# Latent attention by pairs: the weighted values of an old couple ahead of the turns of the last unit's probabilities

## The chip, the cores and the metric

The kernel runs on one core of one Trainium2 chip. The metric is the device time of one launch in microseconds (us). Before the change it is 3948.91 us, the median of 3 runs (3945.37 to 3950.83). A core has five engines with an instruction stream each: TensorE (PE, matrix products; PEld is its weight load), VectorE (DVE), ScalarE (ACT), GpSimd (POOL) and SyncE (SP, which starts transfers). They work in the order of their own streams and meet through semaphores.

## The reference, cut to what matters

The program is a two-layer backbone for 1024 latent tokens and 256 context tokens. In each layer three groups of heads work on parts of one projection; the change touches the third, multi-head latent attention with 8 heads:

```python
def block_softmax_attention(q, k, v):
    ...
    def one_block(qi):                                   # 128 queries
        s = jnp.einsum('bqhd,bkhd->bhqk', qi, k, preferred_element_type=jnp.float32)
        p = jax.nn.softmax(s, axis=-1).astype(v.dtype)
        return jnp.einsum('bhqk,bkhd->bqhd', p, v)
```

Queries and keys are 96 wide (64 plus 32 rotary columns), values 64. A latent query block reads all 1280 keys (latent and context). In the first layer the 256 context tokens have queries too, which read only the 256 context keys; in the second layer they have none.

## The kernel before, in words

All matrix products are float32 of full accuracy, as sums of products of rounded high and low parts ("three_pass", L150 to L154: three matrix products for one).

`phase_latent` (L1557) works through **units**. A unit is one head and one block of 128 queries, in the order pair of heads, head, block: 80 units in the first layer (per head 8 latent and 2 context blocks, so 20 per pair of heads), 64 in the second (8 per head, 16 per pair). Two units that follow one another form a **couple**, whose values are weighted together. A unit goes through these stations, and it takes several steps of the loop to get through them:

1. *Scores* (`score`, TensorE): the products of queries and keys into PSUM banks 0 to 2, in two parts (512 and 768 keys); a context unit has one part of 256. There is room for one unit's scores only, so that each part waits until ScalarE has taken the exponentials of the unit before (`exped`).
2. *Maximum* (`maximum`, VectorE, L1923 and L1927) and *exponentials* (`exp`, ScalarE, L1757).
3. *Turns* (`turn_probs`, TensorE, L2031): transposes of the probabilities in blocks of 128x128, ten for a latent unit in three parts of 4, 4 and 2, two for a context unit. Each part goes into one of four banks in a ring, which the products of the next pair's queries, keys and values ("makes", `make`) share. `bank_free` waits until VectorE or ScalarE has emptied the bank that is used again.
4. *High and low parts* of the turned probabilities (`probs_hi`, ScalarE, L1767; `probs_lo`, VectorE, L1943), which empty the bank.
5. *Weighted values* (`weigh`, TensorE, L2051): for a couple ten blocks of keys with two products each into bank 7, in two halves in two steps, half 0 in an even step and half 1 in an odd one. After half 1 four small products spread the inverted sums (L2059). A couple of context units has two blocks, one for each half.
6. *Out* (`out`, ScalarE, L1775 to L1777): three copies take the couple's result out of bank 7. `norm` (GpSimd, L1856 and L1859) scales it into its place.

Bank 7 holds one couple only. So half 0 of couple m waits for the copies of couple m-1: `pe.wait_ge(out_moved.sem, out_moved[m - 1])`.

Every engine has the loop over steps j written out in an order of its own. In step j TensorE has, in this order:

- the first part of the scores of unit j
- the third part of the turns of unit j-2
- the second part of the scores of unit j
- the first two parts of the turns of unit j-1
- half j%2 of the weighted values of couple (j-4)//2
- a make, in those steps that have one

Makes lie in steps 0 to 2, and for each of the pairs 1 to 3 in 12 steps of the first layer (steps 5 to 16 of the 20 steps of the pair before) and in 10 of the second (5 to 14 of 16). The last pair's steps have none.

ScalarE has in step j: the high parts of unit j-2 (three parts; the third needs the turns that TensorE does in the same step behind the first part of the scores), the copy of the make of step j-1 (`copy`, L1748), in even steps *out* of couple (j-6)//2, and then the exponentials of unit j. VectorE has in step j: the maximum of the first part, the low part of the first turned part of unit j-2 (and of the second, where TensorE needs that bank in this step), the maximum of the second part, the rest of the low parts, and in odd steps the inverted sums.

When the last couple is stored, the phase ends and the next one (`phase_hyena`) begins.

Of the kernel before, what the change touches and what calls it, by code (L numbers as in the profile page):

```python
# [149 lines left out]
def three_pass(pe, out, lhs, rhs, start, stop):  # L150

    pe.matmul(out, lhs[0], rhs[0], start=start, stop=False)  # L152
    pe.matmul(out, lhs[0], rhs[1], start=False, stop=False)  # L153
    return pe.matmul(out, lhs[1], rhs[0], start=False, stop=stop)  # L154
# [1402 lines left out]
def phase_latent(kit, l):  # L1557
# [51 lines left out]
    def keys(unit):  # L1609

        return [range(4), range(4, 10)] if unit[2] < LAT_TILES else [range(8, 10)]

    def turned_parts(n):

        return [(0, 4), (4, 4), (8, 2)] if units[n][2] < LAT_TILES else [(0, 2)]
# [4 lines left out]
    def queries(p, s):  # L1620
        return [("q", p, s, c) for c in range(chunks)]
# [77 lines left out]
    with nc.Block() as block:  # L1699
# [269 lines left out]
        def _(pe):  # L1969
            def bank_free(item):  # L1970

                if ring_at[item] < T_RING:
                    return
                past = ring[ring_at[item] - T_RING]
                if past in lo_d.at:
                    pe.wait_ge(lo_d.sem, lo_d[past])
                elif past in copied.at:
                    pe.wait_ge(copied.sem, copied[past])
                else:
                    pe.wait_ge(p_lo.sem, p_lo[past])  # L1980

            def make(m):
                kind, p, s, c = m
                bank = bank_of(m)
                cols, n = span(c)
                if kind == "kr":
                    for t in range(n // P):
                        wide = kr_wide[:, GROUPS[c][0] + t:GROUPS[c][0] + t + KR_AHEAD + 1, :].rearrange("p t n -> p (t n)")
                        last = pe.transpose(bank[0:MLA_QK, t * P:(t + 1) * P], wide, kit.ident[:])
                elif kind == "v":  # L1990
                    for t in range(n // P):
                        tile = slice(cols.start + t * P, cols.start + (t + 1) * P)
                        last = three_pass(pe, bank[:, t * P:(t + 1) * P], [a[:, 2, tile] for a in (ch, cl)],
                                          [a[:, PAIR * MLA_NOPE:] for a in (ukvh, ukvl)], True, True)
                elif kind == "k":
                    last = three_pass(pe, bank[:, 0:n], [a[:, 0:P] for a in (ukvh, ukvl)], [a[:, 2, cols] for a in (ch, cl)],
                                      True, True)
                else:
                    for k in range(2):
                        last = three_pass(pe, bank[:, 0:n], [a[:, k, s * HEAD_W:(s + 1) * HEAD_W] for a in (uqh, uql)],  # L2000
                                          [a[:, k, cols] for a in (ch, cl)], k == 0, k == 1)
                last.then_inc(made.sem, 1)

            def score(n, k):
                p, s, t = units[n]
                part = keys(units[n])[k]
                at = k * len(keys(units[n])[0]) * P
                if n:
                    pe.wait_ge(exped.sem, exped[(n - 1, min(k, len(keys(units[n - 1])) - 1))])
                if k == 0 and t == 0:  # L2010
                    if p == 0 and s == 0:
                        pe.wait_ge(lo_d.sem, lo_d[queries(0, 0)[-1]])
                        pe.wait_ge(kr_spread.sem, kr_spread.total)
                    else:
                        pe.wait_ge(lo_p.sem, lo_p[queries(p, s)[-1]])
                k0, end = part[0] * P, (part[-1] + 1) * P
                q_slot, k_slot = (PAIR * p + s) % Q_SLOTS, (p % 2) * PAIR + s
                while k0 < end:
                    w = min(end - k0, 512)
                    last = three_pass(pe, psf[:, at:at + w], [a[:, q_slot, t * P:(t + 1) * P] for a in (qh, ql)],  # L2020
                                      [a[:, k_slot, k0:k0 + w] for a in (kh, kl)], True, True)
                    at, k0 = at + w, k0 + w
                last.then_inc(scored.sem, 1)

            def turn_probs(n, k):
                pe.wait_ge(exped.sem, exped[(n, len(keys(units[n])) - 1)])
                at, c = turned_parts(n)[k]
                bank_free((n, k))
                bank = t_bank(n, k)
                for m in range(c):  # L2030
                    last = pe.transpose(bank[:, m * P:(m + 1) * P], pe_[:, n % 2, (at + m) * P:(at + m + 1) * P],  # L2031
                                        kit.ident[:])
                last.then_inc(p_turned.sem, 1)

            def weigh(m, half):

                p, s, t = units[2 * m]
                if half == 0:
                    if m >= 1:
                        pe.wait_ge(out_moved.sem, out_moved[m - 1])  # L2040
                    if m == 0:
                        pe.wait_ge(lo_d.sem, lo_d[("v", 0, 0, 2)])
                    elif s == 0 and t == 0:
                        pe.wait_ge(lo_p.sem, lo_p[("v", p, 0, 2)])
                    pe.wait_ge(p_lo.sem, p_lo[(2 * m + 1, len(turned_parts(2 * m + 1)) - 1)])
                total = sum(len(k) for k in keys(units[2 * m]))
                first = keys(units[2 * m])[0][0]
                for k in range(half * total // 2, (half + 1) * total // 2):
                    w = v[p % 2][:, first + k, s].rearrange("p a b -> p (a b)")
                    for probs in (ph, pl):  # L2050
                        pe.matmul(psf[:, O0:O0 + 2 * P], w, probs[m % 2][:, k].rearrange("p a b -> p (a b)"),  # L2051
                                  start=k == 0 and probs is ph, stop=k == total - 1 and probs is pl)
                if half == 1:

                    pe.wait_ge(inverted.sem, inverted[m])
                    r = s * MLA_V
                    for i in range(2):
                        at = (2 * m + i) % SUM_RING
                        last = pe.matmul(psf[r:r + MLA_V, O0 + (2 + i) * P:O0 + (3 + i) * P],  # L2059
                                         rinv[:, at:at + 1].broadcast_to([P, MLA_V]), kit.ident[:], start=True, stop=True)  # L2060
                    last.then_inc(weighed.sem, 1)
# [10 lines left out]
            for j in range(n_units + 4):  # L2072
                if j < n_units:
                    score(j, 0)
                if 0 <= j - 2 < n_units and len(turned_parts(j - 2)) == 3:
                    turn_probs(j - 2, 2)
                if j < n_units and len(keys(units[j])) == 2:
                    score(j, 1)
                if 0 <= j - 1 < n_units:
                    for k in range(min(2, len(turned_parts(j - 1)))):  # L2080
                        turn_probs(j - 1, k)
                if 0 <= j - 4 - j % 2:
                    weigh((j - 4) // 2, j % 2)
                if j in made_in:
                    m = made_in[j]
                    if m[0] == "k" and m[3] == 0:
                        pe.wait_ge(w_lo.sem, w_lo[m[1]])
                    bank_free(m)
                    make(m)
# [1131 lines left out]
```

## Time and profile before

| | |
|---|---|
| time, median of 3 | 3948.91 us (3945.37 to 3950.83) |
| time of the profiled execution | 3948.27 us |
| its span in the profile | 3946.4 us, 53247 instructions |
| TensorE busy with matmuls | 3643.4 us, 92% of the span |
| VectorE, ScalarE, GpSimd busy | 2129.9 us (54%), 1417.4 us (36%), 1366.5 us (35%) |
| latent attention, first layer (652.5 to 1051.8 us) | 399.3 us, of which TensorE busy 366.7 |
| latent attention, second layer (2640.2 to 2974.2 us) | 334.0 us, of which TensorE busy 322.3 |

The span is the time from the first to the last instruction that was recorded; the execution's own time is 1.9 us longer. A timeline is a list of instructions in order of time: start, duration, engine, line, operation, tiles, shape, count, and in brackets how long the engine had stood still before and what released it. The end of a matmul is modelled, and matmuls overlap in the pipeline, so the length of work on TensorE is best read from start to start. A row of a stretch has its begin and end, its length, the busy time of each engine with the count of instructions, the granted clock of TensorE (1.00 is 2.4 GHz, 0.50 is 1.2 GHz), and the share and GB/s of the transfers.

### The profile page before, as it was taken

Reading aid. Unit: us, or ns where it says so; the run is one execution under the profiler, and the core shown is the slowest. Engines: PE = TensorE matmul, PEld = TensorE weight load, DVE = VectorE, ACT = ScalarE, POOL = GpSimd, SP = SyncE. Lnnn points to the kernel's source line nnn. Section 1 sums busy time; section 2 is a strip of 40 time slices with the busy share of each in tenths; the row PEclk is TensorE's granted clock in tenths of the full one; section 3 lists DMA queues with packets and bytes.
Section 4 is the critical chain, followed back from the end, with each engine's and each line's share of the span. In section 5 each row is a group of like instructions: output and inputs, shape, how many; then the busy total and the mean of one; then the engine's idle time right before and its main releaser. Section 6 shows DMA issues by size and latency. Waiting matters only on the chain. (4 is left out here: it accounts for less than half of the span.)

```text
span 3946.4 us, 53247 instructions
## 1 busy us (share of the span) xinstructions
PE 3643.4 (92%) x19584; PEld 3058.6 (78%) x19584; DVE 2129.9 (54%) x3793; ACT 1417.4 (36%) x2845; POOL 1366.5 (35%) x1239
## 2 busy tenths in 40 slices
PE   7989997999779899999999899969996989999997
PEld 3668996777667688888888679958886768888886
DVE  5468435666676444444444583356676555544544
ACT  3341125666513522222222412246672252222222
POOL 1121122555100055454554421126630005544554
PEclk8989977999889999999999899879998999999999
DMA  5245201001324111111111162010014311111111
GB/s 206 104 168 186 82 4 41 12 8 40 122 78 163 43 43 32 32 43 43 43 32 32 69 202 79 4 39 10 6 39 165 150 43 50 52 48 43 53 52 49
DMA packets 153895, 266.96 MB, mean 68 GB/s; under 512 B 8968, under 2 KB 122777, under 8 KB 151290
## 3 DMA queue, kind: packets, MB, share of 16 engines
q1 hardware_dynamic: 143452, 212.38, 16.2%
q0 software_dynamic: 6352, 46.01, 3.0%
q10 hardware_dynamic: 3920, 6.29, 0.5%
q8 instruction: 107, 1.75, 0.2%
q14 instruction: 64, 0.52, 0.0%
HBM read 229.10 MB, written 33.59 MB: 67 GB/s over the span
## 5 line engine op out<-in xcount | busy, mean ns | idle before, releaser
L2990 POOL TENSOR_TENSOR x<-x,mlp_tmp 128x512 f32<-128x512 f32 x576 | 785.3, 1394 | 1323.7 <-DVE mlp_tmp L2971 1318.5
L2971 DVE TENSOR_TENSOR mlp_tmp<-psum,gate 128x512 f32<-128x512 f32 x576 | 391.7, 689 | 273.1 <-POOL x L2990 194.5
L152 PE MATMUL psum<-act_hi,w_hi 128*128 128x512 f32 (+1 forms) x1280 | 472.6, 369 | 14.4 <-DVE w_lo L2949 14.4
L153 PE MATMUL psum<-act_lo,w_hi 128*128 128x512 f32 (+1 forms) x1280 | 472.3, 369 | 0.0
L154 PE MATMUL psum<-act_hi,w_lo 128*128 128x512 f32 (+1 forms) x1280 | 472.1, 369 | 0.0
L152 PE MATMUL psum<-w_hi,hidden_hi 128*128 128x512 f32 x1152 | 449.9, 391 | 0.0
L153 PE MATMUL psum<-w_lo,hidden_hi 128*128 128x512 f32 x1152 | 448.5, 389 | 0.0
L154 PE MATMUL psum<-w_hi,hidden_lo 128*128 128x512 f32 x1152 | 448.3, 389 | 0.0
L2963 DVE TENSOR_TENSOR hidden_lo<-square,hidden_hi 128x512 fp32r<-128x512 f32 x160 | 102.3, 639 | 591.9 <-ACT hidden_hi L2935 591.9
L1923 DVE TENSOR_REDUCE att_max<-psum 128x1 f32<-128x512 f32 (+2 forms) x272 | 217.4, 799 | 259.7 <-PE psum L154 259.5
L2927 ACT ACTIVATE relu<-psum 128x512 f32<-128x512 f32 x160 | 88.8, 555 | 666.0 <-PE psum L154 666.0
L152 PEld LDWEIGHTS psum<-act_hi,w_hi 128*128 128x128 f32 x1280 | 242.2, 189 | 56.0 <-DVE w_lo L2949 15.2
L1757 ACT ACTIVATE probs<-psum,att_max 128x512 f32<-128x512 f32 (+2 forms) x272 | 208.5, 771 | 190.5 <-DVE att_max L1927 189.8
L153 PEld LDWEIGHTS psum<-act_lo,w_hi 128*128 128x128 f32 x1280 | 242.2, 189 | 40.6
L154 PEld LDWEIGHTS psum<-act_hi,w_lo 128*128 128x128 f32 x1280 | 242.2, 189 | 40.3
L152 PE MATMUL psum<-w_in_hi,act_hi 128*128 128x256 f32 (+1 forms) x912 | 259.2, 284 | 0.0
L154 PE MATMUL psum<-w_in_hi,act_lo 128*128 128x256 f32 (+1 forms) x912 | 256.8, 282 | 0.0
L153 PE MATMUL psum<-w_in_lo,act_hi 128*128 128x256 f32 (+1 forms) x912 | 256.8, 282 | 0.0
L152 PEld LDWEIGHTS psum<-w_hi,hidden_hi 128*128 128x128 f32 x1152 | 216.3, 188 | 47.6 <-DVE mlp_tmp L2971 3.6
L154 PEld LDWEIGHTS psum<-w_hi,hidden_lo 128*128 128x128 f32 x1152 | 216.3, 188 | 45.2
L153 PEld LDWEIGHTS psum<-w_lo,hidden_hi 128*128 128x128 f32 x1152 | 216.4, 188 | 43.7
L2923 ACT ACTIVATE w_hi<-w_raw 128x1024 fp32r<-128x1024 f32 x64 | 64.2, 1051 | 467.5 <-PE psum L154 467.5
(386 smaller groups left out, 8238.6 us busy)
## 6 DMA issues: line engine op xcount, KB each, us to landing
w_raw<-in_mlp_w SPq DMA_DIRECT2D x128, 512.0 KB, 3.8
side_w<-in_w_ada SPq DMA_DIRECT2D x40, 1024.0 KB, 6.5
w_raw<-in_w_in SPq DMA_DIRECT2D x32, 512.0 KB, 4.8
hy_ahead<-in_hy_ahead POOLq DMA_DIRECT2D x8, 2048.0 KB, 12.6
open_tab<-in_hy_ahead POOLq DMA_DIRECT2D x8, 1024.0 KB, 13.0
spec_scratch<-open_staged SPq DMA_DIRECT2D x16, 512.0 KB, 2.7
hy_spec<-spec_scratch SPq DMA_DIRECT2D x16, 512.0 KB, 3.5
hy_back<-in_hy_back POOLq DMA_DIRECT2D x2, 4096.0 KB, 29.9
```

The source lines that it names most:

```text
L152: pe.matmul(out, lhs[0], rhs[0], start=start, stop=False)
L153: pe.matmul(out, lhs[0], rhs[1], start=False, stop=False)
L154: return pe.matmul(out, lhs[1], rhs[0], start=False, stop=stop)
L1757: act.activation(pe_[:, n % 2, at:end], psf[:, at:end], ACT.Exp, scale=SCALE, bias=mx[:, n % 2, 1:2], accum_out=sums[:, k, n % SUM_RING:n ...
L1923: dve_last = dve.tensor_reduce(mx[:, n % 2, 6 + k:7 + k], psf[:, at:at + len(part) * P], AX.X, ALU.max)
L2923: act.activation(w2h[:, f], raw2[:, f], ACT.Copy).then_inc(w2_hi.sem, 1)
L2927: act.activation(relu[:, i % 2, 0:n], ps[:, i % 4, 0:n], ACT.Relu).then_inc(relued.sem, 1)
L2963: dve.tensor_tensor(hlo[:, g % 2, f, 0:n], square[:, i % 2, 0:n], hh[:, g % 2, f, 0:n].bitcast(F32), ALU.subtract).then_inc(h_lo.sem, 1)
L2971: dve.tensor_tensor(tmp[:, j % 2, :], ps[:, 4 + j % 4, :], gate[:, int(t >= LAT_TILES), 512 * h:512 * h + 512], ALU.mult).then_inc(gated.s ...
L2990: pool.tensor_tensor(a, a, tmp[:, j % 2, :], ALU.add).then_inc(added.sem, 1)
```

## The change

Two lines move. In TensorE's loop the weighted values of the old couple come ahead of the first two parts of the turns of unit j-1, directly behind the second part of the scores. Nothing else moves: the order of the other engines and the ring of banks stay as they are.

```diff
                 if j < n_units and len(keys(units[j])) == 2:
                     score(j, 1)
+                if 0 <= j - 4 - j % 2:
+                    weigh((j - 4) // 2, j % 2)
                 if 0 <= j - 1 < n_units:
                     for k in range(min(2, len(turned_parts(j - 1)))):
                         turn_probs(j - 1, k)
-                if 0 <= j - 4 - j % 2:
-                    weigh((j - 4) // 2, j % 2)
                 if j in made_in:
```

The waits go with their functions: `turn_probs` waits for the exponentials of its unit and for its bank, `weigh` for `out_moved` of the couple before (half 0), for the low parts of its second unit (half 0) and for the inverted sums (half 1).

## Rows read from the trace of the kernel before

**Rows 1.** Stretches: us, busy PE, PEld, DVE, ACT, POOL, granted clock
```profile
683.50:750.10 66.60, 62.51 (x405) 52.47 (x403) 37.62 (x77) 42.16 (x107) 48.66 (x55) 1.00 0.00 1
...
2741.80:2800.90 59.10, 57.07 (x369) 47.80 (x367) 36.27 (x70) 37.86 (x92) 40.98 (x47) 1.00 0.01 1
```

**Rows 2.** Waits of PE over the whole span: us in total, times, longest
```profile
PE psum L2031 <- DVE probsT_lo L1943: 23.6, 69, 1.2
...
PE psum L152 <- ACT probs L1757: 12.7, 17, 1.2
```

**Rows 3.** Timeline, PE, an even step with a make, second layer
```profile
2766.86 0.28 PE L154 MATMUL psum<-kT_hi,qT_lo 96*128 96x256 f32 x1
2767.34 1.23 PE L2031 MATMUL psum<-ident,probs 128*128 128x128 f32 x8 [0.20 <-DVE probsT_lo L1943]
2768.32 0.36 PE L2051 MATMUL psum<-probsT_hi,v_parts 128*128 128x256 f32 x1
...
2769.60 0.22 PE L152 MATMUL psum<-w_ukv_hi,lat_hi 128*128 128x128 f32 x1
```

**Rows 4.** Timeline, ACT, the same step
```profile
2766.13 0.38 ACT L1767 ACTIVATE probsT_hi<-psum 128x256 fp32r<-128x256 f32 x1 [1.30 <-PE psum L2031]
...
2767.54 0.38 ACT L1777 ACTIVATE att_o_lo<-psum 64x256 f32<-64x256 f32 x1
```

**Rows 5.** Timeline, PE, the odd step with a make behind it
```profile
2772.80 0.28 PE L154 MATMUL psum<-kT_hi,qT_lo 96*128 96x256 f32 x1
2773.28 1.23 PE L2031 MATMUL psum<-ident,probs 128*128 128x128 f32 x8 [0.20 <-DVE probsT_lo L1943]
2774.26 0.36 PE L2051 MATMUL psum<-probsT_hi,v_parts 128*128 128x256 f32 x1
```

**Rows 6.** Timeline, PE, an even step without a make, second layer
```profile
2927.49 0.28 PE L154 MATMUL psum<-kT_hi,qT_lo 96*128 96x256 f32 x1
2927.61 1.04 PE L2031 MATMUL psum<-ident,probs 128*128 128x128 f32 x8
2928.40 0.37 PE L2051 MATMUL psum<-probsT_hi,v_parts 128*128 128x256 f32 x1
...
2929.88 0.50 PE L152 MATMUL psum<-kT_hi,qT_hi 96*128 96x512 f32 x1
```

**Rows 7.** Timeline, ACT, the same step
```profile
2927.68 0.38 ACT L1777 ACTIVATE att_o_lo<-psum 64x256 f32<-64x256 f32 x1
```

**Rows 8.** Timeline, ACT then PE, another even step without a make, second layer
```profile
2803.31 0.38 ACT L1777 ACTIVATE att_o_lo<-psum 64x256 f32<-64x256 f32 x1
...
2803.77 0.37 PE L2051 MATMUL psum<-probsT_hi,v_parts 128*128 128x256 f32 x1
```

**Rows 9.** Timeline, ACT then PE, the last even step with a make of a pair
```profile
2704.49 0.38 ACT L1777 ACTIVATE att_o_lo<-psum 64x256 f32<-64x256 f32 x1
...
2705.01 0.36 PE L2051 MATMUL psum<-probsT_hi,v_parts 128*128 128x256 f32 x1
```

**Rows 10.** Timeline, ACT then PE, step 24 of the first layer
```profile
777.34 0.38 ACT L1777 ACTIVATE att_o_lo<-psum 64x256 f32<-64x256 f32 x1
...
777.77 0.39 PE L2051 MATMUL psum<-probsT_hi,v_parts 128*128 128x256 f32 x1 [0.20 <-ACT att_o_lo L1777]
```

**Rows 11.** Timeline, ACT then PE, step 8 of the first layer (a context unit)
```profile
697.32 0.38 ACT L1777 ACTIVATE att_o_lo<-psum 64x256 f32<-64x256 f32 x1
...
698.30 0.36 PE L2051 MATMUL psum<-probsT_hi,v_parts 128*128 128x256 f32 x1
```

**Rows 12.** Timeline, PE, step 9 of the first layer (a context unit)
```profile
701.33 0.38 PE L2031 MATMUL psum<-ident,probs 128*128 128x128 f32 x2
702.95 0.41 PE L2031 MATMUL psum<-ident,probs 128*128 128x128 f32 x2 [1.23 <-DVE probsT_lo L1943]
703.11 0.37 PE L2051 MATMUL psum<-probsT_hi,v_parts 128*128 128x256 f32 x1
```

**Rows 13.** Busy time by stretch (columns as in rows 1), step 4 of the first layer
```profile
672.82:678.72 5.90, 5.85 (x29) 4.96 (x29) 3.33 (x6) 3.01 (x8) 3.62 (x5) 0.71 0.15 39
```

## The prediction

> **What bounds the kernel now.** I read the busy time by stretch first. Where the next pair's makes lie, TensorE is busy 57.07 of 59.10 us in the second layer and 62.51 of 66.60 in the first, at the full clock; every other engine has a quarter or more to spare [rows 1]. So here each delay on TensorE's stream sets the end, and the phase's end starts the next phase. Then I read the waits of TensorE. Its commonest wait in this phase is that of the turns for a bank of the ring, 69 times, 23.6 us; the first part of the scores waits for exponentials 17 times, 12.7 us, nearly all in the first layer's steps around the context units [rows 2]. Last I read the timeline step by step on TensorE and ScalarE together.
>
> How much the wait for a bank costs is seen from start to start. In an even step with a make the first weighted product comes 1.46 us after the last product of the scores [rows 3], and in the odd step behind it as well [rows 5]. In a step without the wait it is 0.91 us [rows 6]. So the wait costs 0.55 us, though the row shows only 0.20 us of standing still. The Trainium skill ("Perfetto Trace Analysis", Identifying the Most-Contended Engine) says that matmul busy time is a poor measure on TensorE because matmuls are pipelined; by that the 0.20 us is a lower end and the start to start time the price. The trace agrees: 0.20 shown against 0.55.
>
> **The change part by part.** It adds and removes no instruction. In each step half a couple's weighted values and two parts of the turns (eight transposes, 0.79 us from start to start [rows 6]) change places. No transfer and no other engine's order moves.
>
> *Odd steps, half 1.* It waits only for the inverted sums, done a step before. It fills the time in which the bank comes free, and the turns behind it find the bank empty. With a make in this or the step before, that gains 0.55 us; without one there is no wait now and nothing changes. The turns are up to 2 us later, which costs nothing while ScalarE is still at the exponentials: it takes the high parts of these turns only after them.
>
> *Even steps, half 0.* This is the step that decides. Half 0 waits until the three copies of *out* have emptied bank 7. They sit on ScalarE behind the third high part, which waits for turns of this same step, and behind the copy of the last make. In the step of [rows 3, 4] the third high part starts at 2766.13 and the last copy ends at 2767.54 + 0.38 = 2767.92, 0.9 us after TensorE has issued the scores (2766.86 + 0.12). Today the turns lie in that gap, with their wait for the bank, and the weighted values start 0.40 us after the copies. Ahead of the turns they would stand still until the copies end. Where TensorE waits for them today, it starts 0.05 us after their end [rows 10]. So with g the time from the end of the copies to the first weighted product now, the weighted values move forward by g - 0.05, the turns of 0.79 us go behind them, and the next instruction comes later by 0.79 + 0.05 - g = 0.84 - g. Behind TensorE's head stand the turns, the make and the next scores; maximum and exponentials wait for those.
>
> An even step with a make has g = 0.40, so +0.44 us. The last such step of a pair has g = 2705.01 - 2704.87 = 0.14, +0.70 [rows 9]. In an even step without a make the next scores already come 1.48 us after the first weighted product against 1.28 to the make in [rows 3], as they wait for exponentials, so 0.20 of slack goes off. g is 0.34 [rows 6, 7] or 0.08 [rows 8]: +0.30 or +0.56. Where the weighted values wait for the copies already, g = 0.05: +0.79 [rows 10].
>
> The second layer, by stretches of 16 steps from step 5. Even steps 6, 8, 10 and 12: 4 x 0.44 = 1.76; step 14: 0.70; odd steps 7, 9, 11 and 13: -4 x 0.55 = -2.20. Step 15 still gains, but step 16 gives it back, since there ScalarE works without a gap from the exponentials of step 15 through the copies, and the copies end when they did: the two together +0.56, as each of steps 18 and 20: 3 x 0.56 = 1.68. Sum +1.94, and three such stretches +5.8. The last pair from step 54 on has no makes: four steps of the 0.34 kind and one of the 0.08 kind, 1.76; at the end the turns of the last unit push the second half and its copies back by 0.79. Layer: +8.4 us.
>
> The first layer, by stretches of 20 from step 5. Steps 6, 12, 14: 1.32; 16: 0.70; 13 and 15: -1.10. Step 7 gains, but in step 8 ScalarE is gapless again and g = 698.30 - 697.70 = 0.60: the two together +0.24 [rows 11]. Step 9, an odd one with a context unit, is the best of all: the bank holds the turns until 702.95, while half 1 could start at 701.49, behind two transposes of 0.16: 703.11 - 701.49 - 0.16 = -1.46 [rows 12]. Steps 17 and 18: +0.79 together; step 24: +0.79. Steps 10 and 11 and 19 to 23: nothing, as the bank is free there, or the scores wait for exponentials up to 1.2 us [rows 2], which covers it. Sum +1.28, three times +3.8. The last pair: 0.30, 0.56, three times 0.79, and 0.16 for the last turns: +3.4. Layer: +7.2 us.
>
> Together +15.6 us on the profiled execution's own 3948.27 us (span 3946.4): 3963.9 us. The median of the runs is 0.64 us above it, so I forecast 3964 us. Bounds of each kind: an odd step gains between the 0.20 shown and 0.55; I take 0.55, as it is the difference of two starts. An even step costs 0.84 - g if the copies keep their distance from the scores; if ScalarE's copies came just in time it would gain the 0.55 too.
>
> **The rivals.**
>
> *The copies don't hold half 0.* Then every step that waits for a bank gains: per stretch ten steps in the second layer (5.5 us), and in the first eight of 0.55, step 9 with 1.46 and steps 8 and 18 with 1.2 and 0.8 (together 7.9): three stretches of each, 40 us, 3909 us, faster. The 69 bank waits speak for it [rows 2]. Against it: in step 24 the weighted values wait for the copies even from their late place [rows 10]. It decides from the point at which the last copy ends before the scores are issued; in [rows 3, 4] 0.9 us are missing. Chance 0.05.
>
> *Gains and losses cancel.* In the steps with makes they nearly do by my own sum (-2.20 against 2.46). If the steps without makes had more slack than 0.20 us behind the exponentials, the rest would vanish: 3949 us, within 4 either way. The start of the next scores, 0.20 us behind what the products alone would need [rows 3, 6], speaks against it. Chance 0.13.
>
> *The bank's wait gives back only what the row shows.* Then the 18 odd steps that I count at 0.55 give 0.20: 18 x 0.35 = 6.3 more, and 3970 us. Chance 0.10.
>
> *The clock falls.* The stretch of the first layer that holds the idle times of 1.2 us [rows 12] still has the full clock, 1.00, that is 2.4 GHz [rows 1]. At the phase's start, behind slow steps, one step of 5.90 us had a mean of 0.71 [rows 13], between the two levels, and so lost some 5.90 x 0.29 = 1.7 us (estimate). The new waits of 0.9 us come in some 30 even steps; if every third went so, 17 us would be added: 3981 us. [...] Chance 0.04.
>
> **How the numbers follow.** My forecast has a chance of 0.68, with a range of its own from 3956 to 3971 us: the even steps' g may shift by 0.2 us either way in some 35 steps (7 us). To hold 8 in 10 I widen it towards the cancelling case and the two slower ones: 3952 to 3973 us. A measurement of this kernel tells about 0.2%, 7.9 us, from no change. Slower by more than that, over 3956.8: 0.64 of the forecast's 0.68, with 0.10 and 0.04, 0.78. Within: 0.03 of the forecast's and 0.12 of the cancelling case, 0.15. Faster: 0.05, and the rest of both, 0.07.
>
> **What would show it.** In the changed kernel the wait of the turns for low parts should nearly vanish from the second layer, and a wait of the weighted values for the copies (L1777) should stand in nearly every even step, about 0.8 us in those with a make. An odd step with a make should be about 0.55 us shorter from scores to scores, an even one about 0.44 longer; the latent phases should be 7 and 8 us longer, and all else the same. If half 0 starts right behind the scores in even steps, or if the copies end earlier in their step than now, the prediction is wrong.

## The result, and the profile after

The changed kernel takes 3976.67 us, the median of 4 runs (3971.5 to 3979.71), beside 3949.87 us for the kernel before on the same chip (4 runs, 3945.37 to 3951.35). The ratio is 1.0067, 95% interval 1.0052 to 1.0082: slower by 26.8 us, where 15 were forecast. The time lies above the predicted range.

The profiled execution took 3979.71 us, its span is 3977.8 us, and 31.4 us are to be found against the execution before. From the first score product to the end of the last copy of *out* (both read from the timelines):

| | before | after | growth | forecast |
|---|---|---|---|---|
| latent attention, first layer | 398.7 us | 417.0 us | +18.3 | +7.2 |
| latent attention, second layer | 350.0 us | 360.3 us | +10.3 | +8.4 |
| everything else | 3197.7 us | 3200.5 us | +2.8 | 0 |

The second layer's phase is longer here than in the table of the kernel before, which counts it from 2640.2 us: its first score product starts at 2624.20. The 2.8 us outside the two phases have no counterpart in the change: the stretch between the phases alone ranges from 1571.9 to 1577.6 us over the twelve profiled executions of this study, whatever the order.

The list of waits of TensorE over the span, for the line of the weighted values and that of the scores:

```profile
engine line waited for: us in total, times, longest us
PE psum L2051 <- ACT att_o_lo L1777: 65.7, 63, 2.5
...
PE psum L152 <- ACT probs L1757: 8.3, 17, 1.2
```

The wait of the weighted values for the last copy of *out* now heads the list; before, the turns' wait for low parts was the phase's commonest [rows 2]. The costliest groups, with idle time of the engine just before them in the last column:

```profile
L2031 PE MATMUL psum<-ident,probs 128*128 128x128 f32 x1312 | 197.6, 281 | 0.6 <-DVE probsT_lo L1943 0.6
```

So 23.6 us of waits for a bank are gone but for 0.6, and 65.7 us of waits for the copies stand where there were 4.9. Now an even step with a make, the one of [rows 3, 4], on TensorE:

```profile
2789.78 0.28 PE L154 MATMUL psum<-kT_hi,qT_lo 96*128 96x256 f32 x1
2790.87 0.39 PE L2051 MATMUL psum<-probsT_hi,v_parts 128*128 128x256 f32 x1 [0.82 <-ACT att_o_lo L1777]
...
2792.16 1.03 PE L2031 MATMUL psum<-ident,probs 128*128 128x128 f32 x8
2792.95 0.30 PE L152 MATMUL psum<-w_ukv_hi,lat_hi 128*128 128x128 f32 x1
...
2796.22 0.28 PE L154 MATMUL psum<-kT_hi,qT_lo 96*128 96x256 f32 x1
2796.34 0.28 PE L2051 MATMUL psum<-probsT_hi,v_parts 128*128 128x256 f32 x1
...
2798.20 1.09 PE L2031 MATMUL psum<-ident,probs 128*128 128x128 f32 x8
```

and the copy on ScalarE:

```profile
2790.44 0.38 ACT L1777 ACTIVATE att_o_lo<-psum 64x256 f32<-64x256 f32 x1
```

The scores' last product starts at 2789.78, the copy ends at 2790.82, and the weighted values start 0.05 us later. From the scores' last product to the make it is 3.17 us, where [rows 3] has 2.74: +0.43. In the odd step behind it (the three rows from 2796.22 on) the weighted values follow the scores at once and the turns find their bank free, without a wait; that step, [rows 5], is 0.61 us shorter than before from scores to scores.

What was not in the forecast stands in the steps in which a context unit's scores are the new ones. Two of them, steps 18 and 58 of the first layer, with the same wait:

```profile
754.08 0.38 PE L2051 MATMUL psum<-probsT_hi,v_parts 128*128 128x256 f32 x1 [2.47 <-ACT att_o_lo L1777]
...
755.38 1.84 PE L2031 MATMUL psum<-ident,probs 128*128 128x128 f32 x8
756.87 0.56 PE L152 MATMUL psum<-kT_hi,qT_hi 96*128 96x256 f32 x1
...
965.38 0.38 PE L2051 MATMUL psum<-probsT_hi,v_parts 128*128 128x256 f32 x1 [2.47 <-ACT att_o_lo L1777]
...
966.68 1.03 PE L2031 MATMUL psum<-ident,probs 128*128 128x128 f32 x8
```

and the busy times and granted clock of steps 18, 28 and 58 and of the phase (columns as in rows 1):

```profile
750.77:756.87 6.10, 3.63 (x25) 3.40 (x24) 2.54 (x7) 4.18 (x11) 2.67 (x5) 0.88 0.01 3
799.93:808.00 8.07, 5.88 (x32) 5.39 (x31) 2.16 (x5) 4.63 (x13) 6.98 (x11) 0.79 0.00 0
...
962.07:967.47 5.40, 2.93 (x26) 2.70 (x24) 2.54 (x7) 3.88 (x11) 4.02 (x7) 1.00 0.36 114
...
690.00:1062.00 372.00, 331.26 (x2163) 286.22 (x2161) 220.57 (x462) 238.88 (x598) 183.82 (x217) 0.98 0.04 16
```

TensorE stands for 2.47 us in both steps. Behind the wait in step 18 it works at half rate for a while: eight transposes take 1.49 us from start to start (755.38 to 756.87), where they take 0.79 in step 58 (966.68 to the step's end at 967.47). Steps 18 and 28 have clocks of 0.88 and 0.79, step 58 has 1.00. From step 5 on, as long as TensorE has products to do, there are six such stretches inside the two phases of this profile: behind the waits of steps 18, 28, 38, 48 and 68 of the first layer, and in the tail of the second (a wait of 2.42 us at 2993.87). The kernel before has none there. A drop is worth about 1.6 us: step 28 lasts 8.07 us with it and step 8, its like, 6.47 without; steps 18 and 19 together are 2.96 us longer than before, 58 and 59 together 1.35. Six drops, some 9.7 us, are the larger part of what the forecast lacks; whether the clock or the lateness makes the difference is what the runs below had to tell apart.

### The profile page after: what moved, and what is told of

The parts are those of the page before. It is cut to its first block and busy times, and to the rows that moved or that the text cites. A ratio compares the mean times of both kernels' runs of the same rounds, so it can differ in the third digit from the quotient of the medians.

```text
span 3977.8 us, 53247 instructions
## 1 busy us (share of the span) xinstructions
PE 3637.8 (91%) x19584; PEld 3067.0 (77%) x19584; DVE 2126.0 (53%) x3793; ACT 1422.8 (36%) x2845; POOL 1366.8 (34%) x1239
## 5 line engine op out<-in xcount | busy, mean ns | idle before, releaser
L2051 PE MATMUL psum<-probsT_hi,v_parts 128*128 128x256 f32 x656 | 173.4, 298 | 65.7 <-ACT att_o_lo L1777 65.7
```

## The experiments

**Theory.** The change loses in the even steps, since half 0 stands until ScalarE's copies have left bank 7; it gains in the odd steps; and standing still for 2 us or so brings the half rate, which costs on top. **Rivals.** What the odd steps gain is handed to the even ones; the order itself is bad (the turns come late); the half rate falls into time that is lost anyway.

**Odd steps alone** (`odd_only`):

```diff
-                if 0 <= j - 4 - j % 2:
+                if 0 <= j - 4 - j % 2 and j % 2 == 1:
                     weigh((j - 4) // 2, j % 2)
...
                         turn_probs(j - 1, k)
+                if 0 <= j - 4 - j % 2 and not (j % 2 == 1):
+                    weigh((j - 4) // 2, j % 2)
```

> The weighted values stand ahead of the turns in odd steps (half 1) alone; in even steps the order is that of before. Theory A (the change loses in even steps, where half 0 waits for the copies of out, and gains in odd ones, where the wait for the bank is filled): all the gains stay and all the losses go. The odd steps measured in the changed kernel are 0.55 to 0.61 us shorter with a make and 1.47 us shorter in step 9; with what steps 8 and 16 give back about -7.5 us in the second layer and -8.5 in the first: about 3934 us (3928 to 3941), and no half-rate stretch inside the latent phases. Theory B (what an odd step gains is only handed to the next even step, where ScalarE's chain through the copies decides): 3945 to 3952 us.

Measured: 3932.65 us (5 runs) beside 3950.65; ratio 0.9961, interval 0.9948 to 0.9975. Theory A, within 2 us. In the step of [rows 3] the turns wait for their bank as before, in the odd step behind it nothing waits:

```profile
2759.78 1.23 PE L2031 MATMUL psum<-ident,probs 128*128 128x128 f32 x8 [0.19 <-DVE probsT_lo L1943]
...
2765.23 0.28 PE L154 MATMUL psum<-kT_hi,qT_lo 96*128 96x256 f32 x1
2765.35 0.28 PE L2051 MATMUL psum<-probsT_hi,v_parts 128*128 128x256 f32 x1
```

In the second layer odd steps with a make are 0.58 to 0.61 us shorter than before (0.49 in the last of a pair) and even steps with a make unchanged to 0.02; step 9 of the first layer is 1.46 us shorter, its step 12 0.5 longer. From step 5 on the clock falls in neither phase. Steps 18, 38 and 58 of the first layer are 0.5 us longer too, and steps 16, 32 and 48 of the second 0.26 each. Over both phases the odd steps gain some 20 us, and later steps give back some 4 of them: about four fifths are kept.

**Even steps alone** (`even_only`): the same edit with `j % 2 == 0`.

> The weighted values stand ahead of the turns in even steps (half 0) alone; in odd steps the order is that of before. Theory A: the losses of the changed kernel (26.8 us) without the 16 us that its odd steps gain: about 3990 us (3984 to 3998), waits of TensorE for the last copy in nearly every even step, and half-rate stretches behind the longest of them. Theory B (odd steps' gain is handed on): a later arrival in the even steps shortens the wait for the copies there by as much, so 3974 to 3982 us.

Measured: 3988.19 us; ratio 1.0097, interval 1.0081 to 1.0112. Theory A, within 2 us. The costliest groups show both waits side by side:

```profile
L2031 PE MATMUL psum<-ident,probs 128*128 128x128 f32 x1312 | 195.1, 276 | 9.8 <-DVE probsT_lo L1943 9.8
...
L2051 PE MATMUL psum<-probsT_hi,v_parts 128*128 128x256 f32 x656 | 177.7, 305 | 59.4 <-ACT att_o_lo L1777 59.4
```

The two halves of the change add up to less than the whole: -18.0 and +37.5 us against the kernel before make +19.5, where the whole measured +26.8. Of the 7.3 us between, two half-rate stretches more (six in the changed kernel's profile, four in this one) are some 3.2, and in the second layer steps that cost 0.15 to 0.2 us more with both halves than with each alone (8, 16 and 17 of a stretch above all) make 2.3; the rest is less than the intervals can tell.

**Old order in the context units' even steps** (`after_old_ctx`):

```diff
+                late = j % 2 == 0 and j < n_units and len(keys(units[j])) == 1
-                if 0 <= j - 4 - j % 2:
+                if 0 <= j - 4 - j % 2 and not late:
                     weigh((j - 4) // 2, j % 2)
...
                         turn_probs(j - 1, k)
+                if 0 <= j - 4 - j % 2 and late:
+                    weigh((j - 4) // 2, j % 2)
```

> The changed kernel, but in the eight even steps whose scores are a context unit's (8, 18 to 78 of the first layer) the turns stand ahead of the weighted values as before. In the changed kernel these steps hold waits of 2.0 to 2.5 us and five of the six new half-rate stretches. Theory A (each such wait costs 0.8 us by its lateness, and a drop of the clock 1.6 us more): eight steps at 0.8 and five drops at 1.6, less what an odd step gains ahead of them stays: 3977 - 6.4 - 8 = 3962 us (3959 to 3966), no half-rate stretch left inside the first layer's phase. Theory B (the half rate only falls into time in which TensorE has to wait anyway, and costs nothing): 3970 us (3968 to 3973), though the drops go.

Measured: 3964.48 us; ratio 1.0035, interval 1.0021 to 1.0049. 12.2 us less than the changed kernel for eight steps of 144: Theory A. The first layer's phase has its full clock again:

```profile
690.00:1050.00 360.00, 326.42 (x2174) 279.35 (x2172) 222.46 (x463) 240.07 (x601) 185.44 (x218) 1.00 0.05 16
```

**Work in place of the wait** (`after_fill`): 16 redundant score products into columns that nothing reads, so that the wait's end stays and only the standing still goes.

```diff
+                if j < n_units and len(keys(units[j])) == 1 and j % 2 == 0:
+                    p, s, t = units[j]
+                    pe.wait_ge(exped.sem, exped[(j - 1, 1)])
+                    for _ in range(16):
+                        pe.matmul(psf[:, 1280:1536], qh[:, (PAIR * p + s) % Q_SLOTS, t * P:(t + 1) * P],
+                                  kh[:, (p % 2) * PAIR + s, 8 * P:10 * P], start=True, stop=True)
                 if 0 <= j - 4 - j % 2:
                     weigh((j - 4) // 2, j % 2)
```

> The changed kernel, with 16 redundant score products (128x256, into columns of PSUM that nothing reads) ahead of half 0 in the same eight steps, behind the exponentials of the unit before: TensorE works on during 1.9 us of the wait of 2.0 to 2.5 us, and the wait's end stays where it is. Theory A (standing still brings the half rate, and that costs 1.6 us each time): five drops go, 3969 us (3966 to 3972). Theory B (the drops cost nothing, or come from something else in these steps): 3975 to 3985 us, or the half-rate stretches stay.

Measured: 3969.72 us; ratio 1.0047, interval 1.0033 to 1.0061: 6.9 us less than the changed kernel by doing more. Step 18 on TensorE:

```profile
749.00 2.18 PE L2083 MATMUL psum<-kT_hi,qT_hi 96*128 96x256 f32 x16
751.43 0.39 PE L2051 MATMUL psum<-probsT_hi,v_parts 128*128 128x256 f32 x1 [0.26 <-ACT att_o_lo L1777]
...
752.73 1.04 PE L2031 MATMUL psum<-ident,probs 128*128 128x128 f32 x8
```

and steps 18, 28 and the phase by stretch:

```profile
748.12:753.53 5.41, 5.12 (x42) 4.68 (x40) 2.55 (x7) 3.88 (x11) 2.70 (x5) 1.00 0.01 3
795.71:802.20 6.49, 6.25 (x48) 5.78 (x46) 2.17 (x5) 4.52 (x13) 5.90 (x9) 1.00 0.00 0
690.00:1050.00 360.00, 335.98 (x2273) 291.52 (x2272) 218.58 (x457) 235.54 (x591) 181.73 (x214) 1.00 0.05 16
```

The weighted values wait for the copies all the same, as the 0.26 shows, and step 18 lasts 5.41 us as step 58 of the changed kernel does (5.40), step 28 lasts 6.49 as step 8 there (6.47). The lateness stayed, the half rate went, and the time went with it. The 6.9 us are the difference of two medians whose runs overlap a little; step by step, the first layer from step 5 on is 7.8 us shorter in the profiled execution than in the changed kernel's, which is five drops of 1.6. This is the run that shows the clock as a cost of its own, and standing still as its cause.

**Copies behind two high parts** (`after_out_early`, and `before_out_early` as its control with TensorE's order of before):

```diff
                 if 0 <= j - 2 < n_units:
-                    probs_hi(j - 2)
+                    probs_hi(j - 2, [0, 1])
+                if 0 <= j - 6 and j % 2 == 0:
+                    out((j - 6) // 2)
+                if 0 <= j - 2 < n_units:
+                    probs_hi(j - 2, [2])
                 if j - 1 in made_in:
                     copy(made_in[j - 1])
-                if 0 <= j - 6 and j % 2 == 0:
-                    out((j - 6) // 2)
```

In this cut `probs_hi` takes the numbers of the parts that it is to do.

> The changed kernel, and on ScalarE the three copies of out come behind the first two high parts, ahead of the third high part and of the make's copy. Theory A (the place of the copies on ScalarE makes the loss): the copies fill the time in which ScalarE waits for the third turned part (1.30 us in rows 4), end before the scores are issued, and half 0 starts right behind the scores. The wait for L1777 nearly vanishes (under 8 us in all), so do the half-rate stretches, and every step that waited for a bank gains: 3909 to 3922 us. Theory B (the order itself costs: the turns 0.8 us later make high parts, exponentials and scores later): 3949 us or more. Theory C (the copies push the third high part back, and with it the copy of the make and the exponentials): the wait only moves to the scores or the bank, 3930 to 3950 us.

> The kernel before with the same move on ScalarE, as a control. Theory A (in the kernel before TensorE hardly waits for the copies: 7 waits, 4.9 us): -5 to 0 us, 3944 to 3950. Theory B (the earlier copies shorten ScalarE's chain to the exponentials, whatever TensorE's order): 3925 to 3940 us. Theory C (the third high part and the bank come free later): 3952 to 3965 us.

Measured: 3945.52 us with the new order (11 runs; ratio 0.9985, interval 0.9976 to 0.9994) and 3950.15 us with the old one (11 runs; 0.9999, 0.9990 to 1.0008). The control can't be told from no change, as Theory A had it: the place of the copies alone is worth too little for the times to tell. With the new order it is worth 31 us, but the expectation of 3909 to 3922 failed. Even steps with a make did as hoped (0.45 to 0.56 us shorter than before in the second layer, but for step 8 of each stretch). Those without one kept their wait; ScalarE in step 16 of the second layer:

```profile
2717.74 1.08 ACT L1767 ACTIVATE probsT_hi<-psum 128x512 fp32r<-128x512 f32 x2
2718.85 0.38 ACT L1775 ACTIVATE att_rec<-psum 64x256 f32<-64x256 f32 x1
...
2719.63 0.38 ACT L1777 ACTIVATE att_o_lo<-psum 64x256 f32<-64x256 f32 x1
2720.03 0.38 ACT L1767 ACTIVATE probsT_hi<-psum 128x256 fp32r<-128x256 f32 x1
```

and TensorE in the same step:

```profile
2720.06 0.39 PE L2053 MATMUL psum<-probsT_hi,v_parts 128*128 128x256 f32 x1 [0.81 <-ACT att_o_lo L1777]
```

In a step without a make ScalarE has no gap between the exponentials and the copies' end: two high parts and three copies, 2.3 us, begin only when the exponentials are done, at 2717.74. None of the three theories said so: the wait neither vanished nor moved to another line. The 36 waits that are left take 33.4 us, and four half-rate stretches of the first layer (steps 38, 48, 58 and 78) stand with them.

**Copies first** (`after_out_first`), and the same with the old order in the context units' even steps (`out_first_old_ctx`, which adds the edit of `after_old_ctx`):

```diff
+                if 0 <= j - 6 and j % 2 == 0:
+                    out((j - 6) // 2)
                 if 0 <= j - 2 < n_units:
                     probs_hi(j - 2)
                 if j - 1 in made_in:
                     copy(made_in[j - 1])
-                if 0 <= j - 6 and j % 2 == 0:
-                    out((j - 6) // 2)
```

> The changed kernel, and on ScalarE the three copies of out come first in their step, ahead of all high parts: right behind the exponentials of the unit before, 1.1 us earlier than in the run with the copies behind two high parts, which still left 36 waits of 33.4 us in the steps without a make. Theory A (the wait for the copies is all that is wrong with the new order): the waits stay in the context units' steps alone (eight of 1 us), every step with a make gains, the steps without are as before: 3918 us (3910 to 3928). Theory B (the high parts 1.2 us later hold the banks and the low parts, and so the turns or the weighted values): 3935 us or more.

> The kernel of the run before this one, with the old order in the eight even steps of context units. Theory A: no wait for copies over 0.3 us is left and no half-rate stretch in either latent phase; 3 to 12 us less than the run before this one, 3908 to 3920 us. Theory B (in those steps the exponentials of the unit before hold everything, in either order): within 3 us of it.

Measured: 3930.41 us (ratio 0.9949, interval 0.9936 to 0.9963) and 3945.08 us (0.9993, 0.9984 to 1.0002). The first lies 2.4 us above its range. The waits for copies are down to 11.6 us, none longer than 1.2, and from step 5 on the clock keeps its full rate in both phases; but in even steps without a make the copies now stand ahead of the high parts, and VectorE has to wait for those. Step 18 of the second layer on VectorE:

```profile
2714.66 0.69 DVE L1923 TENSOR_REDUCE att_max<-psum 128x1 f32<-128x512 f32 x1 [1.09 <-PE psum L154]
2715.89 0.69 DVE L1943 TENSOR_TENSOR probsT_lo<-psum,probsT_hi 128x512 fp32r<-128x512 f32 x1 [0.54 <-ACT probsT_hi L1767]
2716.50 0.95 DVE L1923 TENSOR_REDUCE att_max<-psum 128x1 f32<-128x768 f32 x1
```

and TensorE at the end of that step:

```profile
2718.56 0.50 PE L152 MATMUL psum<-kT_hi,qT_hi 96*128 96x512 f32 x1 [0.61 <-ACT probs L1757]
```

The low part waits 0.54 us for its high part, the second maximum stands behind it, the exponentials behind that, and the next scores wait 0.61 us: the step is 0.54 us longer than before, by the mechanism of Theory B though not at its price.

The second run refutes both of its theories: 14.7 us more instead of less. In the context units' steps the old order needs a bank early, whose low parts now come behind the copies. Step 28 on TensorE, and its stretch:

```profile
797.79 1.69 PE L2031 MATMUL psum<-ident,probs 128*128 128x128 f32 x8 [2.13 <-DVE probsT_lo L1943]
```

```profile
794.92:802.92 8.00, 5.87 (x32) 5.21 (x31) 2.26 (x5) 4.65 (x13) 6.00 (x10) 0.79 0.00 0
```

Another wait, of the turns for low parts, of about the same length, and the same half rate: five of these steps (18, 28, 38, 48, 58) have it. So the drop doesn't belong to the weighted values or to the copies; it follows the standing still of TensorE, whatever ends it.

**Each step its best order** (`mixed`; `mixed_makes` has `j in made_in` alone):

```diff
+    ahead = lambda j: j >= 6 and (j in made_in or (j < n_units and len(keys(units[j])) == 1))
...
+                if 0 <= j - 6 and j % 2 == 0 and ahead(j):
+                    out((j - 6) // 2)
                 if 0 <= j - 2 < n_units:
                     probs_hi(j - 2)
...
-                if 0 <= j - 6 and j % 2 == 0:
+                if 0 <= j - 6 and j % 2 == 0 and not ahead(j):
                     out((j - 6) // 2)
...
-                if 0 <= j - 4 - j % 2:
+                if 0 <= j - 4 - j % 2 and (j % 2 or ahead(j)):
                     weigh((j - 4) // 2, j % 2)
...
                         turn_probs(j - 1, k)
+                if 0 <= j - 4 - j % 2 and not (j % 2 or ahead(j)):
+                    weigh((j - 4) // 2, j % 2)
```

> Each step gets the order that was best for it in the runs so far. Odd steps: weighted values ahead of the turns. Even steps with a make or a context unit's scores: the same, and the copies of out come first on ScalarE in that step. All other even steps: turns first and copies last, as before. Theory A (steps add up, each worth what it was in the run it was taken from): the run with the copies first in all even steps had +0.54 or so in each even step without a make, 0.74 in steps 24, 44 and 64, and +0.99 in steps 16, 32 and 48 of the second layer; without these some 15 us less than its 3930.4: 3915 us (3911 to 3921). Theory B (a step that switches orders hands its cost to the next): 3922 to 3932 us.

> As the run before this one, but the context units' even steps without a make (18, 38, 58, 68 and 78 of the first layer) keep the old order too. In the run with the new order in odd steps alone steps 18, 38 and 58 lasted 0.46 us longer than with the copies first, 68 and 78 0.45 longer. Theory A: 2 us more than the run before this one, 3917 us (3912 to 3923). Theory B (a wait of 1 us in those steps is enough for a half-rate stretch): as much or less than the run before this one.

Measured: 3920.95 us (ratio 0.9925, interval 0.9912 to 0.9939) and 3922.25 us (0.9931, 0.9917 to 0.9945) beside 3948.53. `mixed` beats both kernels, by 27.6 and some 56 us. Stretches that hold most of its latent phases:

```profile
680.00:1035.00 355.00, 335.56 (x2254) 288.70 (x2252) 232.80 (x478) 246.50 (x620) 188.83 (x223) 1.00 0.05 17
2650.00:2945.00 295.00, 291.35 (x1987) 255.80 (x1985) 203.54 (x403) 212.78 (x522) 163.42 (x187) 1.00 0.05 19
```

The waits for copies are down to 12.8 us and those of the turns to 1.3:

```profile
L2034 PE MATMUL psum<-ident,probs 128*128 128x128 f32 x1312 | 193.5, 276 | 1.3 <-DVE probsT_lo L1946 1.3
...
L2054 PE MATMUL psum<-probsT_hi,v_parts 128*128 128x256 f32 x656 | 167.5, 290 | 12.8 <-ACT att_o_lo L1778 12.8
```

Step by step the parts do add up: the even steps without a make are back at the length of before to 0.02 us (step 16 of the second layer keeps the +0.27 that the odd step ahead of it hands on), those with one keep their gain, and the phases are 17.3 and 16.2 us shorter than before. The whole gained only 29.3 us in the profiled span, since the part between the phases was 3.7 us longer there; that is within what it ranges over in these executions, and why it varies was not tried. Some 1.6 of the first layer's 17.3 us are no gain of the order either: step 4 was at half rate for a while in the profiled execution of before, and in this one it was not. The time lies at the upper end of Theory A's range (3911 to 3921). The two versions can't be told apart by their times; their steps 18, 38, 58, 68 and 78 differ by 0.43 to 0.46 us as expected, and Theory B of the second doesn't hold: in these steps of `mixed` no half-rate stretch followed waits of up to 1.22 us.

## Why the prediction missed, step by step

*The copies hold half 0 in even steps, and TensorE restarts 0.05 us behind them.* It held: 63 waits for L1777, and 0.05 us in the step shown. The rival that they don't is refuted by the same rows.

*The bank's wait costs 0.55 us, not the 0.20 that its row shows.* Held: odd steps with a make were 0.58 to 0.61 us shorter in the second layer, step 9 of the first 1.47 against a forecast of 1.46. The rival that counts only 0.20 is refuted by `odd_only`. The Trainium skill ("Perfetto Trace Analysis", Identifying the Most-Contended Engine) calls matmul busy time a poor measure of how near TensorE is to its limit, because pipelined instructions look smaller in the trace. The idle time shown between them misleads as well, as the runs show: the row showed 0.20 and the steps gave 0.6.

*Even steps, 0.84 - g.* The formula held, each term a little low:

| even step | forecast | measured |
|---|---|---|
| with a make, second layer | +0.44 | +0.53 to +0.55 (step 8: +0.49) |
| last with a make (14) | +0.70 | +0.79 to +0.81 |
| odd step 15 and step 16 together | +0.56 | +0.56 to +0.58 |
| without a make, pairs 1 to 3 | +0.56 | +0.60 to +0.63 |
| without a make, last pair (54 to 60) | +0.30 | +0.33 to +0.35 |

To the make's start the step shown grew by 0.43; the rest of the 0.53 lies in the make itself, which takes 1.37 us instead of 1.29 behind the turns. Up to the last step the second layer grew by 7.85 us; 8.4 less the 0.79 of the tail, 7.6, were forecast. The cancelling rival is refuted: the steps without a make had only the slack that was read.

*The first layer's stretch of 20 steps: 1.28 forecast, 2.2 without its drops.* Here two terms were mis-sized above all. I had taken steps 13 and 14 for copies of those of the second layer, -0.55 and +0.44; they were -0.27 and +0.82 (timeline of the changed kernel, TensorE):

```profile
726.89 0.50 PE L152 MATMUL psum<-kT_hi,qT_hi 96*128 96x512 f32 x1 [0.17 <-ACT probs L1757]
...
730.19 0.38 PE L2051 MATMUL psum<-probsT_hi,v_parts 128*128 128x256 f32 x1 [1.06 <-ACT att_o_lo L1777]
```

Step 13 has a context couple's short half, two products instead of ten, to put into the bank's wait; the scores behind it wait for exponentials, and in step 14 the copies come 0.2 us later still behind the scores. Steps 13 and 14 are 0.66 of the 0.9 us, steps 6, 12 and 16 with 0.1 each the rest; three stretches make 2.8 us. No experiment isolated this; the two rows and the step lengths are what stands for it.

*The clock.* This is the step that failed, and the largest part of the miss. I priced the rival as waits of 0.9 us in thirty even steps, of which every third would bring the half rate, and gave it 0.04. The waits of that kind, 0.38 to 1.09 us in the changed kernel, brought none. But my step sums carried only by how much each step ends later, not how long TensorE stands in it. In the context units' steps these are far apart: the scores are three products instead of nine, so TensorE reaches half 0 early and stands 1.8 to 2.5 us, though the step ends only some 0.8 to 1.3 us later. I counted 0.79 for steps 17 and 18, which was right without the drop (steps 57 and 58 together are 0.80 us longer), and never asked what a wait of that length does. [Rows 13] gave the price of a drop, 1.7 us, against 1.6 measured.

The trace before was also read too kindly. [Rows 1] and [rows 12] hold waits of 1.2 us at the full clock, but the step of [rows 13] begins with such a wait itself (kernel before, TensorE):

```profile
672.82 0.69 PE L152 MATMUL psum<-kT_hi,qT_hi 96*128 96x512 f32 x1 [1.20 <-ACT probs L1757]
```

The step ahead of it has a clock of 1.00, this one 0.71. In `odd_only` the same step begins with a wait of 1.21 us and keeps 1.00:

```profile
673.36 0.50 PE L152 MATMUL psum<-kT_hi,qT_hi 96*128 96x512 f32 x1 [1.21 <-ACT probs L1757]
```

It lasts 4.35 us there and 5.91 before, 1.56 us more. Seven of the twelve profiled executions have the half rate in this step and five have not, all behind a wait of 1.20 or 1.21 us. So the trace of before already held a drop behind a wait of 1.2 us, and new waits of twice that length should have been priced on their own.

The Trainium skill ("TensorE: Matmul & The Clock Gate", Why this matters for your kernels) advises against idle gaps between bursts of matmuls that are longer than any of these waits, since they bring half rate. Here waits of 1.67 to 2.47 us brought it in about half of the cases, and at the phase's start waits of 1.2 us did; the measurement decides. That it is the gap which does it, `after_fill` bears out: with the gap filled the clock stayed at 1.00.

The sum again, with what was measured: 15.6 forecast, 9.7 for six drops (one of them in the second layer's tail), 2.8 for the stretches of the first layer, and 2.8 outside the phases make 30.9 of the profile's 31.4. Without drops the forecast's own range, 3956 to 3971 us, holds what was measured: 3969.72 with five of the six gone.

## What to carry to other kernels

When an instruction stream is reordered, write down for every step both how much later it ends and how long the engine stands still in it; on TensorE the second has a price of its own. Before work is moved ahead of something that waits, look where its releaser stands in the other engine's stream, and move that first: here the place of three small copies on ScalarE turned +26.8 us into -19, and choosing the order by the kind of step into -28. What is best for one kind of step can be worst for the next, so count them by kind.

## What the runs showed of the hardware

Inside the two phases, from step 5 on and as long as TensorE had products to do, no half-rate stretch followed waits of up to 1.53 us in any run, and some, not all, followed waits of 1.67 to 2.47 us: five of the first layer's eight in the changed kernel, with steps 18 (clock 0.88) and 58 (1.00) at the same 2.47 us. These are waits for copies; waits for low parts in `out_first_old_ctx`, 1.96 to 2.15 us, did the same in five steps. The first five steps don't fit these figures: in step 4 of the first layer a wait of 1.20 us was followed by half rate in seven of the twelve profiled executions, and in step 3 of the second layer in three. So no length from 1.20 us on is shown to be safe everywhere. A drop in mid-phase took 1.6 us from the kernel, and 16 products that nobody reads ahead of each wait took it back. Why of two equal waits only one brings a drop was not settled.
